# Second norm of a decoder layer on one core: the scale applied inside the output projection, the rest in eight pieces

## The chip, the cores and the metric

The kernel runs on one core of a Trainium2 chip. The time is device microseconds (us) of one execution. The engines in this text are PE (TensorE, the matrix engine; "PEld" is its weight load), DVE (VectorE), ACT (ScalarE), POOL (GpSimd) and SP (SyncE, which issues most transfers). Each engine works through its own instructions in order, and waits on semaphores that other engines raise.

## The reference

One inference step of one decoder layer, for 256 prompt positions and 8 sequences of 4 positions each, so T = 256 + 32 = 288 columns, with D_MODEL = 2048 and D_FF = 5632. Everything is float32. What matters here is the middle of the layer:

```python
mod = (jax.nn.silu(c) @ p['w_ada'] + p['b_ada']).reshape(bsz, 6, 1, D_MODEL)
shift1, scale1, gate1, shift2, scale2, gate2 = (mod[:, i] for i in range(6))
...
mix = jax.nn.sigmoid(gate_a) * o_a + jax.nn.sigmoid(gate_b) * o_b
x = x + gate1 * (mix @ p['w_out'])

h2 = _rmsnorm(x, p['norm2_g']) * (1 + scale2) + shift2
u = h2 @ p['w_up']
...
x = x + gate2 * (f @ p['w_down'])

def _rmsnorm(x, g):
    x32 = x.astype(jnp.float32)
    y = x32 * lax.rsqrt(jnp.mean(x32 * x32, axis=-1, keepdims=True) + RMS_EPS)
    return (y * g.astype(jnp.float32)).astype(x.dtype)
```

The modulation (shift, scale, gate) has one row for the prompt and one for each of the 8 sequences: 9 columns (NC).

## The kernel before

Activations lie transposed: channels on the 128 partitions, in 16 row tiles (KD) of 128 channels, and the 288 positions along the free dimension. So `xT`, the residual, is 128 x 16 x 288. A product of a float32 weight and a float32 activation is made from three passes in the format fp32r: each operand is split into a high part and a rest (`hi` and `lo`), and PE adds hi x hi, lo x hi and hi x lo into PSUM.

Weights come in slabs of 256 rows by 512 columns (`raw`, a ring of four). For each slab ACT writes `whi` (`hi`), DVE writes `wlo` (`lo`), and PE then does 24 matmuls: 2 row tiles x 4 column tiles x 3 passes. `whi` and `wlo` have two buffers each, so ACT may split slab s only once PE has used slab s-2 (`slab_used`). The next slab's transfer is issued when `slab_lo` shows that the ring's place is free.

The stages in order are za, rest, attention, merge, out (the output projection, 4 groups of 8 slabs), up (22 groups of 8 slabs) and down (4 groups of 22 slabs). At the end of each group of `out`, DVE multiplies the product by the gate and adds it to `xT` (`residual`, function `evac`: L1801, L1802 and L1807), and raises `out_added`. ACT squares the group's four row tiles (L917), and PE sums the squares over channels with a matmul against a constant (`means`). For the first three groups this sum lies between slabs of the last group. For the last group nothing is left to lie beside.

The second norm then runs so. ACT takes the root (L929), DVE the reciprocal (L1355). After that DVE goes in four quarters of four row tiles (`norm_h`): times the inverse root (L1360, 4 tiles in one instruction), then for each tile scale and shift of the 256 prompt columns (L1377) and the scale of the 32 sample columns (L1378), and at last the shift of the sample columns (L1381), which raises `h_normed`. ACT copies the quarter to `hhi` (`norm_hi`), and DVE subtracts that to get `hlo` (`norm_lo`, L1394). DVE's own order puts the next quarter's L1360 ahead of `norm_lo`, and for the third and fourth quarters a slab's `wlo` behind it. Before the first slab of `up` PE waits for `hlo` of the first quarter, before the third slab for the second quarter, and so on: every second slab has a wait (`products`, `normed_lo`).

The order of all this is the order in which each engine's program is written. There is no scheduler.

Of the kernel before, what the change touches and what calls it, by code (L numbers as in the profile page):

```python
# [31 lines left out]
P = 128  # L32
# [97 lines left out]
def build(nc, d):  # L130
    ctx = ExitStack()
    with ctx:  # L132
        def sem(name):
            return ctx.enter_context(nc.semaphore(name))
# [3 lines left out]
        def at(name, shape, off, dt=F32):  # L138
            return nc.alloc_sbuf_tensor_at(name, shape, dt, offset=base + off)
# [135 lines left out]

        top = zb + 2 * size(KF * T)

        ohi = at("ohi", [P, KA, T], o_h, F32R)
        olo = at("olo", [P, KA, T], o_h + size(KA * T), F32R)
        top = nc.sbuf_usable_end - base  # L280
# [50 lines left out]
        def bc(ap, shape):  # L331
            return ap.to_broadcast(shape)
# [112 lines left out]
        roped = sem("roped")  # L445
        kv_turned = sem("kv_turned")
        kv_rows = sem("kv_rows")
        kv_out = sem("kv_out")
# [94 lines left out]
        def _(sp):  # L543
# [176 lines left out]
            pages("cache_k", 1, keys_turned, lambda p: p + 1)  # L720
            sp.wait_ge(kv_rows, HB)
            for nat, po, so in ((knat, "k_prompt", "k_sample"), (vnat, "v_prompt", "v_sample")):
                sp.dma_start(d[po][0, :, :, :].rearrange("(c p) h f -> p c (h f)", p=P), nat[:, 0:2, :]).then_inc(kv_out, 16)
                sp.dma_start(d[so].rearrange("b t h f -> (b t) (h f)"), nat[0:NB * TS, 2, :]).then_inc(kv_out, 16)
# [6 lines left out]

            n0 = stages["merge"][0]
            sp.wait_ge(values_used, NB * NPG - 4)
            sp.wait_ge(kv_out, 64)
# [30 lines left out]
            sp.wait_ge(outputs_out, 16 * 8)  # L765
            sp.wait_ge(pstate_out, 16 * KA)
            sp.wait_ge(sstate_out, 16 * NB * KA)
            sp.wait_ge(kv_out, 64)


        def landed(name, g, s):
# [125 lines left out]
        def _(act):  # L897

            def copy(o, i, **k):
                return act.activation(o, i, ACT.Copy, **k)  # L900
# [30 lines left out]
            def norm_hi(u, name):  # L931

                first = G(0, None, 0)
                for q in range(4):
                    act.wait_ge(h_normed, 4 * u + q + 1)
                    copy(hhi[:, 4 * q:4 * q + 4, :], sqs[u][:, 4 * q:4 * q + 4, :]).then_inc(normed_hi, 1)
                    if q in (1, 2):
                        hi(name, first, q + 1)

            def ada_rows(n, bank):  # L940

# [298 lines left out]
            norm_hi(1, "up")  # L1240


            cb, w0 = pcol("conv_b"), pcol("conv_w0")
# [64 lines left out]
        def _(dve):  # L1308
# [53 lines left out]
            def norm_h(u, gname, shift, scale, name):  # L1362


                first = G(0, None, 0)
                for s in range(2):
                    lo(name, first, s)
                own(STT(gsc[:, :, :], mod[:, scale:scale + KD, :], 1.0,
                        bc(pcol(gname).unsqueeze(2), [P, KD, NC]), ALU.add, ALU.mult))
                if u:  # L1370
                    inverse_roots(u)
                    own(over_root(u, 0))
                for q in range(4):
                    if u and q:
                        own.wait()
                    for k in range(4 * q, 4 * q + 4):
                        own.inc(TS_(sqs[u][:, k, 0:TP], sqs[u][:, k, 0:TP], gsc[:, k, 0:1], mod[:, shift + k, 0:1], ALU.mult, ALU.add))  # L1377
                        own.inc(TTn(samp(sqs[u][:, k, TP:T]), samp(sqs[u][:, k, TP:T]), bc(gsc[:, k, 1:NC].unsqueeze(2), [P, NB, TS]), ALU.mult))  # L1378
                    own.wait()
                    for k in range(4 * q, 4 * q + 4):  # L1380
                        i = TTn(samp(sqs[u][:, k, TP:T]), samp(sqs[u][:, k, TP:T]), bc(mod[:, shift + k, 1:NC].unsqueeze(2), [P, NB, TS]), ALU.add)  # L1381
                    i.then_inc(h_normed, 1)
                    if u and q < 3:
                        own.inc(over_root(u, q + 1))
                    if q:
                        norm_lo(u, q - 1)
                    if q > 1:
                        lo(name, first, q)
                norm_lo(u, 3)

            def norm_lo(u, q):
                k4 = slice(4 * q, 4 * q + 4)
# [46 lines left out]
            norm_quarter(3)  # L1439
            norm_lo(0, 3)  # L1440

            def plain(name, evac, ends={}):


                ks = stages[name][1]

                def group(g):
                    for s in range(2 if g.first and name == "za" else 0, ks):
                        lo(name, g, s, 3 * P if name == "za" and g.i is None and g.c == 6 else CH)
                        if s == 1 and evac and not g.first:  # L1450
                            evac(g.prev())
                        if g.first and s in ends:
                            ends[s]()
                last = over(dve, stages[name][2], group)
                if evac:
                    evac(last)

            plain("za", None)

# [331 lines left out]
            def residual(name, gate, done, ends):  # L1791

                n0, ks, _ = stages[name]

                def evac(g):
                    b4 = 4 * g.parity
                    dve.wait_ge(slab_used, g.at(ks, n0 + ks))
                    for q in range(4):
                        kc = bass.ds(g.at(4, q), 1)
                        x = fl(xT[:, kc, :])  # L1800
                        STT(x[:, 0:TP], ps[:, b4 + q, 0:TP], mod[:, bass.ds(g.at(4, gate + q), 1), 0], x[:, 0:TP], ALU.mult, ALU.add)  # L1801
                        i = TTn(samp(rsd[:, q, :]), samp(ps[:, b4 + q, TP:T]),  # L1802
                                bc(mod[:, bass.ds(g.at(4, gate + q), 1), 1:NC].rearrange("p o b -> p (o b)").unsqueeze(2), [P, NB, TS]), ALU.mult)
# [7 lines left out]
                plain(name, evac, ends)  # L1811

            residual("out", 32, out_added, {1: lambda: merge_end(last_merge)})
            dve.wait_ge(out_added, 4)
            dve.wait_ge(ada_in_mod, ADA_G)
            norm_h(1, "norm2_g", 48, 64, "up")
            own(dve.memset(ext[:, :, 0:2], 0.0))
            dve.memset(cv[:, :, EPAD - 2:], 0.0).then_inc(zeroed, 1)

# [40 lines left out]
        def _(pe):  # L1860
# [583 lines left out]
            def turn_y(b):  # L2444
                q, mt = b // 3, b % 3
                w = M_ROWS[mt]
                pe.wait_ge(h_normed, 8 + q + 1)
# [57 lines left out]
```

## Time and profile before

| what | us |
|---|---|
| median of three runs | 2501.05 |
| lowest and highest of them | 2497.38 and 2502.79 |
| the profiled execution, its own time | 2494.79 |
| its span in the trace | 2493.0 |

The profiled execution is one more execution, with the hardware profiler. Its span runs from the first to the last instruction, and its own time is 1.79 us longer. The trace gives each instruction's start and duration, and for an engine that was idle, how long it was and what released it. Start times in this text are us from the span's start.

### The profile page before, as it was taken

What the parts mean: (1) busy time and instruction counts of PE and PEld (TensorE: products, weight loads), DVE (VectorE), ACT (ScalarE), POOL (GpSimd) and SP (SyncE); (2) the same over time, 40 slices, a digit from 0 to 9 for tenths busy, and PEclk for the clock granted to TensorE, in tenths of its full rate; (3) what the DMA queues carried; (4) which work ended last, traced back from release to release, by engine and by line L of the source; (5) the groups of instructions that cost most, each with busy time, mean ns of one, the idle gap of its engine ahead of it and who ended that gap; (6) DMA issues with size and microseconds to landing.
All of it is one profiled execution on the core that took longest, in us unless ns stands there. A gap on an engine that the chain in (4) does not pass through costs nothing. (4 is left out here: it accounts for less than half of the span.)

```text
span 2493.0 us, 49844 instructions
## 1 busy us (share of the span) xinstructions
PE 2355.2 (94%) x19856; PEld 2062.2 (83%) x19856; DVE 1111.5 (45%) x1757; ACT 955.5 (38%) x1391; POOL 105.3 (4%) x224
## 2 busy tenths in 40 slices
PE   6899989999999999978988999799999999999998
PEld 2279978878888788756656899699999999999998
DVE  1333354453544535424343454555554545544433
ACT  0134343342433424315333333345555455433333
POOL 0000010000100000000000000000000001000000
PEclk7999999999999999968898999899999999999999
DMA  8865445656656566566888545345555555555543
GB/s 254 299 212 163 145 150 179 198 180 190 183 167 196 181 188 186 173 210 228 291 297 311 165 157 161 110 144 166 163 168 162 166 166 163 168 164 164 164 145 120
DMA packets 322267, 461.06 MB, mean 185 GB/s; under 512 B 37073, under 2 KB 203747, under 8 KB 321635
## 3 DMA queue, kind: packets, MB, share of 16 engines
q1 hardware_dynamic: 314477, 450.39, 57.4%
q10 hardware_dynamic: 7634, 8.38, 1.0%
q8 instruction: 123, 2.02, 0.3%
q14 instruction: 33, 0.27, 0.0%
HBM read 442.83 MB, written 15.86 MB: 184 GB/s over the span
## 5 line engine op out<-in xcount | busy, mean ns | idle before, releaser
L900 ACT ACTIVATE whi<-raw 128x1024 fp32r<-128x1024 f32 x496 | 524.9, 1059 | 888.1 <-PE ps L1864 862.1
L1864 PE MATMUL ps<-hhi,whi 128*128 128x288 f32 x2752 | 836.2, 304 | 14.5 <-DVE hlo L1394 12.6
L1864 PE MATMUL ps<-hhi,wlo 128*128 128x288 f32 x2752 | 814.8, 296 | 0.0
L1864 PE MATMUL ps<-hlo,whi 128*128 128x288 f32 x2752 | 814.2, 296 | 0.0
L1350 DVE TENSOR_TENSOR wlo<-raw,whi 128x1024 fp32r<-128x1024 f32 x384 | 470.1, 1226 | 655.3 <-ACT whi L900 655.3
L1864 PEld LDWEIGHTS ps<-hhi,whi 128*128 128x128 f32 x2752 | 519.7, 189 | 59.2 <-issue 39.8
L1864 PEld LDWEIGHTS ps<-hlo,whi 128*128 128x128 f32 x2752 | 519.9, 189 | 1.2
L1864 PEld LDWEIGHTS ps<-hhi,wlo 128*128 128x128 f32 x2752 | 519.6, 189 | 0.0
L1864 PE MATMUL ps<-fhi,whi 128*128 128x288 f32 x704 | 208.3, 296 | 2.8 <-DVE wlo L1350 2.8
L1864 PE MATMUL ps<-fhi,wlo 128*128 128x288 f32 x704 | 208.0, 296 | 0.0
L1864 PE MATMUL ps<-flo,whi 128*128 128x288 f32 x704 | 207.6, 295 | 0.0
L1502 DVE TENSOR_TENSOR wlo<-raw,whi 128x1024 fp32r<-128x1024 f32 x112 | 136.7, 1221 | 102.8 <-ACT whi L900 102.6
L1864 PE MATMUL ps<-raw,scT 128*32 128x512 f32 x768 | 150.8, 647 | 31.2 <-DMA raw<-in_w_ada 30.6
L1864 PEld LDWEIGHTS ps<-fhi,whi 128*128 128x128 f32 x704 | 132.3, 188 | 3.7 <-DVE wlo L1350 3.5
L1864 PEld LDWEIGHTS ps<-flo,whi 128*128 128x128 f32 x704 | 132.3, 188 | 0.2
L1864 PEld LDWEIGHTS ps<-fhi,wlo 128*128 128x128 f32 x704 | 132.3, 188 | 0.0
L1864 PEld LDWEIGHTS ps<-raw,scT 128*32 128x32 f32 x768 | 21.1, 111 | 85.1 <-DMA raw<-in_w_ada 71.6
L900 ACT ACTIVATE kT<-ps 128x1024 f32<-128x1024 f32 x64 | 65.3, 1021 | 55.8 <-PE ps L2368 55.7
L2368 PE MATMUL ps<-cst,kpage 128*128 128x128 f32 x512 | 80.1, 312 | 6.9 <-DVE qz L1688 6.1
L2368 PEld LDWEIGHTS ps<-cst,kpage 128*128 128x128 f32 x512 | 68.9, 163 | 14.6 <-issue 6.5
L1864 PE MATMUL ps<-mhi,whi 128*128 128x288 f32 x256 | 76.5, 299 | 1.6 <-DVE wlo L1350 1.6
L1864 PE MATMUL ps<-mlo,whi 128*128 128x288 f32 x256 | 75.8, 296 | 0.0
(372 smaller groups left out, 2679.1 us busy)
## 6 DMA issues: line engine op xcount, KB each, us to landing
raw<-in_w_ada SPq DMA_DIRECT2D x192, 512.0 KB, 4.9
raw<-in_w_up SPq DMA_DIRECT2D x352, 256.0 KB, 2.9
raw<-in_w_in SPq DMA_DIRECT2D x160, 512.0 KB, 4.1
raw<-in_w_down SPq DMA_DIRECT2D x88, 512.0 KB, 3.8
kpage<-in_cache_k SPq DMA_DIRECT2D x64, 512.0 KB, 5.2
kpage<-in_cache_v SPq DMA_DIRECT2D x64, 512.0 KB, 5.0
raw<-in_w_out SPq DMA_DIRECT2D x32, 512.0 KB, 3.8
raw<-in_w_proj_a SPq DMA_DIRECT2D x16, 512.0 KB, 3.8
```

The costliest lines, as they stand in the source:

```text
L900: return act.activation(o, i, ACT.Copy, **k)
L1350: TTn(wlo[:, n % 2, :, 0:width], raw[:, n % 4, :, 0:width], whi[:, n % 2, :, 0:width].bitcast(F32), ALU.subtract).then_inc(slab_lo, 1)
L1502: TTn(wlo[:, n % 2, :, :], raw[:, r, :, :], whi[:, n % 2, :, :].bitcast(F32), ALU.subtract).then_inc(slab_lo, 1)
L1864: return pe.matmul(out, lhsT, rhs, start=start, stop=stop, **k)
L2368: i = pe.transpose(pbank(2 * (p % 2) + h // 4)[:, (h % 4) * P:(h % 4 + 1) * P], kpage[:, p, h * P:(h + 1) * P], ident)
```

## The change

It touches the stage `out`, the second norm and PE's waits in the first group of `up`.

- A new buffer `x2` holds the residual times the norm's gain and (1 + scale), without the inverse root. `gsc2` holds norm gain times (1 + scale). `scales2` makes it in the first group of `out`, after its fourth slab.
- `scaled_inputs` writes `x2`, eight instructions for a group's four row tiles. For groups 1 to 3 it runs in the next group after the fifth slab's `wlo`; for the last group it runs right after the residual is added.
- `sh2` holds the shift laid out to full width. `shifts` writes it, five instructions per group of `out`, after the seventh slab's `wlo`.
- The norm proper (`norm_h2`) has eight pieces of two row tiles: a multiplication of `x2` by the inverse root, a wait for it, an addition of `sh2` (both 128 x 576), and one piece later `hlo`. ACT's `hhi` copies are halved to match. `wlo` of the third slab comes behind the fifth piece, that of the fourth slab behind the seventh.
- PE waits for `normed_lo` before each slab of the first group of `up`, not before every second.
- The semaphore `kv_out` is gone; the four transfers that raised it now raise `outputs_out`, and SP's waits count them there.

The new buffers lie over ones that are read for the last time in the stage merge. The core of the diff:

```diff
+            def scaled_inputs(g):
+
+                dve.wait_ge(out_added, g.at(1, 1))
+                for q in range(4):
+                    kc = bass.ds(g.at(4, q), 1)
+                    x, y = (a[:, kc, :].rearrange("p o t -> p (o t)") for a in (xT, x2))
+                    TS_(y[:, 0:TP], x[:, 0:TP], gsc2[:, kc, 0], None, ALU.mult).then_inc(scaled, 1)
+                    TTn(samp(y[:, TP:T]), samp(x[:, TP:T]), bc(gsc2[:, kc, 1:NC].rearrange("p o b -> p (o b)").unsqueeze(2), [P, NB, TS]),
+                        ALU.mult).then_inc(scaled, 1)
+
+            def shifts(g):
+
+                k4 = bass.ds(g.at(4), 4)
+                m4 = bass.ds(g.at(4, 48), 4)
+                dve.tensor_copy(sh2[:, k4, 0:TP], bc(mod[:, m4, 0:1], [P, 4, TP])).then_inc(scaled, 1)
+                for q in range(4):
+                    dve.tensor_copy(samp(sh2[:, bass.ds(g.at(4, q), 1), TP:T].rearrange("p o t -> p (o t)")),
+                                    bc(mod[:, bass.ds(g.at(4, 48 + q), 1), 1:NC].rearrange("p o b -> p (o b)").unsqueeze(2), [P, NB, TS])).then_inc(scaled, 1)
...
+                inverse_roots(1)
+                dve.wait_ge(scaled, 4 * 13)
+                for i in range(8):
+                    k2 = slice(2 * i, 2 * i + 2)
+                    own(TTn(sqs[1][:, k2, :], x2[:, k2, :], bc(rstd[:, :].unsqueeze(1), [P, 2, T]), ALU.mult))
+                    TTn(sqs[1][:, k2, :], sqs[1][:, k2, :], sh2[:, k2, :], ALU.add).then_inc(h_normed, 1)
+                    if i:
+                        norm_lo2(i - 1)
+                    if i in (4, 6):
+                        lo(name, first, i // 2)
+                norm_lo2(7)
...
+                        if s == 4 and later and not g.first:
+                            later(g.prev())
+                        if s == 6 and later:
+                            shifts(g)
...
-                    if g.first and name in ("za", "up") and s % 2 == 0:
-                        pe.wait_ge(normed_lo, (4 if name == "up" else 0) + s // 2 + 1)
+                    if g.first and name == "up":
+                        pe.wait_ge(normed_lo, 4 + s + 1)
```

How the instructions stand in DVE's order is shown at two places. The first is the start of the second norm, from the reciprocal on. In the names `sq_73` is the norm's work buffer, `x_132` is x2 and `sh_134` is sh2. Before:

```order
L1355 RECIPROCAL rstd<-rms 128x288
L1360 TENSOR_TENSOR sq_73<-xT,rstd 128x1152
L1377 TENSOR_SCALAR sq_73<-sq_73,gsc,mod 128x256
L1378 TENSOR_TENSOR sq_73<-sq_73,gsc 128x32
...
L1381 TENSOR_TENSOR sq_73<-sq_73,mod 128x32 x4
L1360 TENSOR_TENSOR sq_73<-xT,rstd 128x1152
...
L1360 TENSOR_TENSOR sq_73<-xT,rstd 128x1152
L1394 TENSOR_TENSOR hlo<-sq_73,hhi 128x1152
```

And now:

```order
L1358 RECIPROCAL rstd<-rms 128x288
L1393 TENSOR_TENSOR sq_73<-x_132,rstd 128x576
L1394 TENSOR_TENSOR sq_73<-sq_73,sh_134 128x576
L1393 TENSOR_TENSOR sq_73<-x_132,rstd 128x576
L1394 TENSOR_TENSOR sq_73<-sq_73,sh_134 128x576
L1404 TENSOR_TENSOR hlo<-sq_73,hhi 128x576
...
L1404 TENSOR_TENSOR hlo<-sq_73,hhi 128x576
L1353 TENSOR_TENSOR wlo<-raw,whi 128x1024
```

The first `hlo` stood behind three L1360 and two quarters of small instructions, 27 in all; now it stands behind four instructions of half the width. The last two rows are the place of the third slab's `wlo`, behind the fourth `hlo`.

The second place is a group of `out` in DVE's loop, from the end of one group's residual to the next one's. Before:

```order
L1807 TENSOR_TENSOR xT<-xT,rsd 128x4x32
L1350 TENSOR_TENSOR wlo<-raw,whi 128x1024 x8
L1801 SCALAR_TENSOR_TENSOR xT<-ps,mod,xT 128x256
L1802 TENSOR_TENSOR rsd<-ps,mod 128x32
L1801 SCALAR_TENSOR_TENSOR xT<-ps,mod,xT 128x256
```

And now (the pair L1371 and L1372 comes four times):

```order
L1828 TENSOR_TENSOR xT<-xT,rsd 128x4x32
L1353 TENSOR_TENSOR wlo<-raw,whi 128x1024 x3
L1371 TENSOR_SCALAR x_132<-xT,gsc_133 128x256
L1372 TENSOR_TENSOR x_132<-xT,gsc_133 128x32
...
L1353 TENSOR_TENSOR wlo<-raw,whi 128x1024 x2
L1379 COPY sh_134<-mod 128x4x256
L1381 COPY sh_134<-mod 128x32 x4
L1353 TENSOR_TENSOR wlo<-raw,whi 128x1024 x3
```

The eight `wlo` that stood in a row now have 13 instructions between them, in two places.

## Rows read from the trace of the kernel before

**Rows 1.** The page: PE's busy time; then who PE waited for.
```profile
PE 2355.2 (94%) x19856; PEld 2062.2 (83%) x19856; DVE 1111.5 (45%) x1757; ACT 955.5 (38%) x1391; POOL 105.3 (4%) x224
...
PE ps L1864 <- DVE hlo L1394: 12.6, 1, 12.6
```

**Rows 2.** Stretches: length, busy time of each engine (instructions), PE's granted clock, DMA.
```profile
1414.00:1416.00 2.00, 0.45 (x5) 0.21 (x3) 2.00 (x5) 1.06 (x1) 0.00 (x0) 1.00 0.00 0
1416.00:1418.00 2.00, 2.00 (x15) 2.00 (x16) 1.05 (x1) 0.00 (x0) 0.00 (x0) 1.00 0.43 109
...
1619.40:1623.10 3.70, 3.65 (x15) 3.68 (x16) 3.67 (x14) 0.00 (x0) 0.00 (x0) 0.50 0.02 4
...
1640.00:2300.00 660.00, 659.07 (x4974) 658.84 (x4973) 326.46 (x350) 316.38 (x426) 48.48 (x130) 1.00 0.53 165
```

**Rows 3.** Timeline of PE: start, duration, instruction, times; in brackets idle before, releaser.
```profile
1603.07 3.74 PE L1864 MATMUL ps<-sq,cst 128*128 128x288 f32 x8 [3.75 <-ACT sq L917]
1619.45 0.58 PE L1864 MATMUL ps<-hhi,whi 128*128 128x288 f32 x1 [12.65 <-DVE hlo L1394]
...
1631.72 0.40 PE L1864 MATMUL ps<-hhi,whi 128*128 128x288 f32 x1 [0.76 <-DVE wlo L1350]
...
1635.02 0.29 PE L1864 MATMUL ps<-hhi,whi 128*128 128x288 f32 x1
```

**Rows 4.** Timeline of DVE from the last residual to the fifth slab's `wlo`.
```profile
1601.43 0.29 DVE L1807 TENSOR_TENSOR xT<-xT,rsd 128x128 f32<-128x128 f32 x1
1604.00 2.36 DVE L1350 TENSOR_TENSOR wlo<-raw,whi 128x1024 fp32r<-128x1024 f32 x2 [2.27 <-ACT whi L900]
...
1607.44 1.95 DVE L1355 RECIPROCAL rstd<-rms 128x288 f32<-128x288 f32 x1 [0.86 <-ACT rms L929]
1609.43 1.36 DVE L1360 TENSOR_TENSOR sq<-xT,rstd 128x1152 f32<-128x1152 f32 x1
1610.82 0.41 DVE L1377 TENSOR_SCALAR sq<-sq,gsc,mod 128x256 f32<-128x256 f32 x1
1611.15 0.18 DVE L1378 TENSOR_TENSOR sq<-sq,gsc 128x32 f32<-128x32 f32 x1
1611.25 0.41 DVE L1377 TENSOR_SCALAR sq<-sq,gsc,mod 128x256 f32<-128x256 f32 x1
...
1616.68 1.35 DVE L1360 TENSOR_TENSOR sq<-xT,rstd 128x1152 f32<-128x1152 f32 x1
1617.95 1.35 DVE L1394 TENSOR_TENSOR hlo<-sq,hhi 128x1152 fp32r<-128x1152 f32 x1
...
1625.80 1.23 DVE L1350 TENSOR_TENSOR wlo<-raw,whi 128x1024 fp32r<-128x1024 f32 x1 [1.72 <-ACT whi L900]
...
1633.00 1.22 DVE L1350 TENSOR_TENSOR wlo<-raw,whi 128x1024 fp32r<-128x1024 f32 x1
```

**Rows 5.** Timeline of DVE in a group of the stage out.
```profile
1530.99 1.23 DVE L1350 TENSOR_TENSOR wlo<-raw,whi 128x1024 fp32r<-128x1024 f32 x1 [1.96 <-ACT whi L900]
```

**Rows 6.** Timeline of DVE in the stage merge, and PE's idle time behind it.
```profile
1410.36 1.35 DVE L1768 TENSOR_TENSOR sgb<-gt,ps 128x1152 f32<-128x1152 f32 x1
...
1414.69 2.36 DVE L1350 TENSOR_TENSOR wlo<-raw,whi 128x1024 fp32r<-128x1024 f32 x2
...
1415.97 0.40 PE L1864 MATMUL ps<-yahi,whi 128*128 128x288 f32 x1 [1.55 <-DVE wlo L1350]
```

**Rows 7.** Groups by form (line, shapes, times, busy us, mean ns): two instructions of width 576.
```profile
L1661 DVE TENSOR_TENSOR qk<-qk,cst 128x576 f32<-128x576 f32 x8 | 6.0, 749 | 0.0
...
L900 ACT ACTIVATE fhi<-ff 128x576 f32 x20 | 13.3, 667 | 0.0
```

**Rows 8.** Timeline of ACT: the first two `hhi` copies and the third and fourth `whi`.
```profile
1613.17 1.16 ACT L900 ACTIVATE hhi<-sq 128x1152 fp32r<-128x1152 f32 x1 [5.84 <-DVE sq L1381]
...
1624.70 1.06 ACT L900 ACTIVATE whi<-raw 128x1024 fp32r<-128x1024 f32 x1 [6.74 <-PE ps L1864]
...
1627.88 1.06 ACT L900 ACTIVATE whi<-raw 128x1024 fp32r<-128x1024 f32 x1 [1.06 <-PE ps L1864]
```

More of the change, by code:

```diff
@@ L276, in build @@
         top = zb + 2 * size(KF * T)
+        x2 = at("x2", [P, KD, T], o_h)
+        gsc2 = at("gsc2", [P, KD, NC], zb)
+        sh2 = at("sh2", [P, KD, T], zb + size(KD * NC))
+        assert size(KD * NC) + size(KD * T) <= o_h - zb
         ohi = at("ohi", [P, KA, T], o_h, F32R)
@@ L447, in build @@
         kv_rows = sem("kv_rows")
-        kv_out = sem("kv_out")
+        scaled = sem("scaled")
         scores_done = sem("scores_done")
@@ L722, in _ @@
             for nat, po, so in ((knat, "k_prompt", "k_sample"), (vnat, "v_prompt", "v_sample")):
-                sp.dma_start(d[po][0, :, :, :].rearrange("(c p) h f -> p c (h f)", p=P), nat[:, 0:2, :]).then_inc(kv_out, 16)
-                sp.dma_start(d[so].rearrange("b t h f -> (b t) (h f)"), nat[0:NB * TS, 2, :]).then_inc(kv_out, 16)
+                sp.dma_start(d[po][0, :, :, :].rearrange("(c p) h f -> p c (h f)", p=P), nat[:, 0:2, :]).then_inc(outputs_out, 16)
+                sp.dma_start(d[so].rearrange("b t h f -> (b t) (h f)"), nat[0:NB * TS, 2, :]).then_inc(outputs_out, 16)
             pages("cache_v", 0, keys_turned, lambda p: NPG + p + 1)
@@ L733, in _ @@
             sp.wait_ge(values_used, NB * NPG - 4)
-            sp.wait_ge(kv_out, 64)
+            sp.wait_ge(outputs_out, 16 * 6)
             for g in range(4):
@@ L763, in _ @@
                 sp.dma_start(d["y_sample"][:, :, cols].rearrange("b t f -> (b t) f"), ynat[0:NB * TS, 2, cols]).then_inc(outputs_out, 16)
-            sp.wait_ge(outputs_out, 16 * 8)
+            sp.wait_ge(outputs_out, 16 * 12)
             sp.wait_ge(pstate_out, 16 * KA)
             sp.wait_ge(sstate_out, 16 * NB * KA)
-            sp.wait_ge(kv_out, 64)
         def landed(name, g, s):
@@ L929, in norm_sums, with norm_hi @@
                 act.activation(rms[:, :], pbank(0)[:, 0:T], ACT.Sqrt, bias=c("eps_rms")).then_inc(rms_done, 1)
-            def norm_hi(u, name):
+            def norm_hi(name):
                 first = G(0, None, 0)
[L934 to L938, printed above, removed]
+                for i in range(8):
+                    act.wait_ge(h_normed, 4 + i + 1)
+                    copy(hhi[:, 2 * i:2 * i + 2, :], sqs[1][:, 2 * i:2 * i + 2, :]).then_inc(normed_hi, 1)
+                    if i in (3, 5):
+                        hi(name, first, (i + 1) // 2)
             def ada_rows(n, bank):
@@ L1239, in _ @@
             norm_sums(1)
-            norm_hi(1, "up")
+            norm_hi("up")
             cb, w0 = pcol("conv_b"), pcol("conv_w0")
@@ L1360, in over_root, with norm_h2 @@
                 return TTn(sqs[u][:, k4, :], xT[:, k4, :], bc(rstd[:, :].unsqueeze(1), [P, 4, T]), ALU.mult)
-            def norm_h(u, gname, shift, scale, name):
+            def scaled_inputs(g):
[13 more added lines that the diff above has]
+                                    bc(mod[:, bass.ds(g.at(4, 48 + q), 1), 1:NC].rearrange("p o b -> p (o b)").unsqueeze(2), [P, NB, TS])).then_inc(scaled, 1)
+            def norm_h2(name):
                 first = G(0, None, 0)
@@ L1367, in norm_h, with norm_lo2 @@
                     lo(name, first, s)
[L1368 to L1389, printed above, removed]
+                inverse_roots(1)
+                dve.wait_ge(scaled, 4 * 13)
+                for i in range(8):
+                    k2 = slice(2 * i, 2 * i + 2)
[6 more added lines that the diff above has]
+                norm_lo2(7)
+            def norm_lo2(i):
+                k2 = slice(2 * i, 2 * i + 2)
+                dve.wait_ge(normed_hi, 4 + i + 1)
+                TTn(hlo[:, k2, :], sqs[1][:, k2, :], hhi[:, k2, :].bitcast(F32), ALU.subtract).then_inc(normed_lo, 1)
             def norm_lo(u, q):
@@ L1440, in _, with plain @@
             norm_lo(0, 3)
-            def plain(name, evac, ends={}):
+            def plain(name, evac, ends={}, later=None):
                 ks = stages[name][1]
@@ L1456, in plain @@
                     evac(last)
+                if later:
+                    later(last)
             plain("za", None)
@@ L1810, in evac, with scales2 @@
                         TTn(yg[:, k4, :], xT[:, k4, :], bc(pcol("normf_g")[:, k4].unsqueeze(2), [P, 4, T]), ALU.mult).then_inc(h_normed, 1)
-                plain(name, evac, ends)
-            residual("out", 32, out_added, {1: lambda: merge_end(last_merge)})
+                plain(name, evac, ends, scaled_inputs if name == "out" else None)
+            def scales2():
+                dve.wait_ge(ada_in_mod, ADA_G)
+                own(STT(gsc2[:, :, :], mod[:, 64:64 + KD, :], 1.0, bc(pcol("norm2_g").unsqueeze(2), [P, KD, NC]), ALU.add, ALU.mult))
+            residual("out", 32, out_added, {1: lambda: merge_end(last_merge), 3: scales2})
             dve.wait_ge(out_added, 4)
-            dve.wait_ge(ada_in_mod, ADA_G)
-            norm_h(1, "norm2_g", 48, 64, "up")
+            norm_h2("up")
             own(dve.memset(ext[:, :, 0:2], 0.0))
@@ L1955, in products @@
                         pe.wait_ge(*needs[s])
-                    if g.first and name in ("za", "up") and s % 2 == 0:
-                        pe.wait_ge(normed_lo, (4 if name == "up" else 0) + s // 2 + 1)
+                    if g.first and name == "up":
+                        pe.wait_ge(normed_lo, 4 + s + 1)
+                    if g.first and name == "za" and s % 2 == 0:
+                        pe.wait_ge(normed_lo, s // 2 + 1)
                     for kt in range(2):
@@ L2446, in turn_y @@
                 w = M_ROWS[mt]
-                pe.wait_ge(h_normed, 8 + q + 1)
+                pe.wait_ge(h_normed, 12 + q + 1)
                 if b < 7:
```

## The prediction

> **What bounds the kernel now.** I read the page first: PE is busy for 2355.2 us of a span of 2493.0, and the longest single wait of PE outside the start is 12.6 us for the first `hlo` of the second norm [rows 1]. In the stage up behind it PE is busy 659.07 of 660.00 us at full clock [rows 2]. So what counts is when up reaches its even pace: every us by which that comes earlier is kept, and work on DVE and ACT elsewhere is free as long as PE does not wait for it.
>
> PE's timeline shows the place in detail [rows 3]. The sum of squares of the last group starts at 1603.07 and takes 3.74, so it ends at 1606.81; then PE is idle for 12.65 and starts on up at 1619.45. It waits once more, 0.76 before the fourth slab at 1631.72, and from the fifth slab at 1635.02 on it runs through. That 1635.02 is my mark: I ask when the fifth slab starts after the change.
>
> DVE's timeline shows why [rows 4]. The reciprocal ends at 1609.39. From there until the first `hlo` at 1617.95 DVE works without a pause: three instructions of 1152 columns, and two quarters of pairs of 0.43 each (1610.82 to 1611.25). DVE sets the time here, by its order and its sum.
>
> **What is moved into the stage out.** All of it lies beside PE's work. A group of out has DVE idle for 1.96 before each `wlo` [rows 5].
>
> `scaled_inputs`: four pairs of one 128x256 and one 128x32 instruction. The nearest rows are the pairs it replaces, 0.43 each, so 1.7 at most. `shifts`: one copy of 128x1024, which I bound from above by the `wlo` of the same size, 1.23, and four copies of 32 columns that follow at 0.10 (1611.15 to 1611.25), so about 1.6 [rows 4]. How much shorter they may be doesn't matter, as a block that fits costs nothing. Both fit in the 1.96, and there is more cover than that: in merge DVE puts 4.33 between two `wlo` (1410.36 to 1414.69) and PE waits 1.55 for it [rows 6], so about 2.8 is free at one place. Cost 0. `scales2` (one instruction of 0.3 that has only changed its place) also 0. With the cover gone, each place would cost its length less 2.8.
>
> For the last group `scaled_inputs` follows the residual, which ends at 1601.72. DVE was idle then for 2.27 until `wlo` at 1604.00, and another 0.86 before the reciprocal [rows 4]. 1.7 fits: the reciprocal stays at 1607.44. The means, the root and the reciprocal are not touched, so the path is the same until 1609.43.
>
> SP's waits move from one semaphore to another at the same points and for the same transfers, and the ring's transfers hang on `wlo` as before. PE's waits per slab instead of per second slab have nothing queued behind them but PE's own matmuls. Both 0.
>
> **The norm itself, from 1609.43.** A `TENSOR_TENSOR` of 576 takes 0.75 [rows 7]. Two such in a row that do not wait for each other start closer: at 1152 columns the duration is 1.35 and the distance 1.27 (1616.68 to 1617.95) [rows 4], so I take 0.67 for 576. Where the next waits for the one before, 0.03 is added to the full duration (1.36 from 1609.43, next at 1610.82), so 0.78. A piece is a multiplication (0.78) and an addition (0.67), 1.45; its `hlo` is 0.67 more.
>
> The first `hlo` stands behind two pieces: 1609.43 + 2.90 = 1612.33, and ends at 1613.08. Its `hhi` is there: ACT's copy of 576 takes 0.67 [rows 7], from 1610.99 to 1611.66. PE started 0.15 after `hlo` ended (1619.30 to 1619.45), so it now starts at 1613.23, which is 6.2 earlier.
>
> This isn't the gain, as DVE has to feed the following slabs. In order:
> - Third slab's `wlo`: behind five pieces and four `hlo`, 7.25 + 2.68, so at 1619.36. Its `whi` waits for PE to end the first slab. That was 5.25 after PE's start (1619.45 to 1624.70) [rows 8], with PE at half clock for 3.7 of it [rows 2]. PE has been idle here for 6.4, and I expect the same start, so `whi` at 1618.48, done at 1619.54, `wlo` at 1619.58 to 1620.81. That is in time: PE ends its second slab at 1621.6.
> - Fourth slab's `wlo`: 1.14 later, then two pieces and two `hlo` (4.24): 1624.96 to 1626.19. PE has ended the third slab at 1624.7 and waits some 1.6.
> - Fifth slab's `wlo`: 1.14, the last piece (1.45) and two `hlo` (1.34) give 1628.89. The last `hlo` waits 0.15 for ACT, the two memsets take 0.07, and the fifth `whi`, which stands behind the last `hhi` on ACT, makes it 0.24 later still: 1629.35, done 1630.57. PE goes on at 1630.6, after another wait of 1.1.
>
> So the fifth slab starts at 1630.62 where it was 1635.02, 4.4 earlier. A first matmul after a wait costs 0.1 more (0.40 against 0.30) [rows 3], which the fifth slab now has: **4.3 us gained**. The same from PE's side: 6.2 at the start, less 2.7 of new waits, plus the 0.76 that was there. From the fifth slab on ACT and DVE are ahead again: PE takes 3.2 for a slab, and `whi` and `wlo` in a row 2.3.
>
> The profiled execution's 2494.79 becomes 2490.5. The median of the runs lies 6.26 above that execution, so I forecast a median of 2501.05 - 4.3 = **2496.8**. That is 0.17%. About 0.2%, or 5.0 us, is what a measurement can tell from no change, and the three runs of before themselves spread over 5.4.
>
> **A rule weighed.** In line, halving an instruction from 1152 to 576 adds little: 0.07 over pure streaming at both widths, by my reading of rows 4. The Trainium skill ("VectorE: DVE Perf Modes", section "The TRN2 errata") says that an operation from SBUF pays a fixed latency per instruction, exposed between instructions, and advises tiles of 512 elements or more. If the whole of an instruction's duration stood between starts, the 16 transitions that I put at 0.67 would be 0.75. The trace's 1.27 against 1.35 speaks against that for 1152, and no row shows it for 576 in line.
>
> **The rivals.**
>
> *PE sets the pace.* If DVE's pieces were faster than by these rows (or their waits shorter), the two new waits of PE would vanish, and the gain would be 6.2 + 0.76 = 6.9: profiled 2487.9, median 2494.1. For it: only the unseen overlap at 576. Against it: all rows of `TENSOR_TENSOR` agree with one column per 1.04 ns, and DVE's sum is 2.7 too long.
>
> *No overlap between the pieces*, the result of the rule above: 16 times 0.08, 1.3 less, gain 3.0: median 2498.1.
>
> *The clock falls again.* PE has just come to 2.4 GHz when the waits of 1.6 and 1.1 come. If they send it back to 1.2 GHz for as long as at the start, 15 matmuls at 0.24 instead of 0.13 cost 1.6, so the gain is 2.7: median 2498.4. Against it: after a wait of 1.55 in merge the clock stayed at 1.00 [rows 2]. For it: that stretch had been at full clock for long, this one has not.
>
> *The cover in out is too thin* (the slower side). Seven places in out get a block on DVE (three `scaled_inputs`, four `shifts`), with addresses that depend on the loop. Each costs its length less 2.8. From 3.4 us a block (twice my bound) on, the seven eat up the 4.3; at 4.2 a block the kernel is 9.8 - 4.3 = 5.5 slower: median 2506.6. The rows allow it only if a broadcast copy of 1024 or the address work takes two or three times what similar instructions take. The residual's instructions in the same loop show nothing like it.
>
> **How the numbers follow.** Forecast (DVE paces, gain 3.4 to 5.4): 0.64, of which 0.18 comes out beyond 5.0 by the length of the pieces or the scatter of the runs. PE paces: 0.14. No overlap: 0.07. Clock: 0.09. Thin cover: 0.06. So faster by over 0.2%: 0.18 + 0.14 = 0.32; within: 0.46 + 0.07 + 0.09 = 0.62; slower: 0.06. Range: from 2494.1 of the first rival to 2498.4 of the clock, both widened by the 2.7 by which single runs lie off the middle: 2491.4 to 2501.1.
>
> **What would show it.** Right: PE's idle time before up near 6.4 instead of 12.65; DVE without a pause from 1609.4 to 1629 but for three waits of 0.1 to 0.3; two waits of PE for `wlo`, about 1.6 and 1.1; starts of the pieces 0.78 and 0.67 apart; the group of out as long as before. Wrong: a wait of PE for `wlo` in out where a new block stands; the reciprocal later than 5.7 after the last residual's end; granted clock under 1.00 behind the fourth slab; a fifth slab that does not start 23 to 25 after the end of the sum of squares (my sum: 1630.6 - 1606.8 = 23.8; before, 28.2).

## The result, and the profile after

| | before | after |
|---|---|---|
| median of the runs, us | 2497.38 (2488.74 to 2502.79, 11 runs) | 2487.87 (2484.84 to 2494.83, 11 runs) |
| profiled execution, us | 2494.79 | 2490.32 |
| its span, us | 2493.0 | 2488.7 |
| mean granted clock | 0.967 | 0.968 |

The ratio of after to before is 0.9974, with a 95% interval of 0.9962 to 0.9987: faster by 0.26%, or 6.5 us (3.2 to 9.5). Both the gain that was forecast, 4.3, and the measured one lie in that interval, but the measured median lies 8.9 below the forecast of 2496.8 and below its range, whose lower end was 2491.4. The reasons are in different places, so I take the mechanism first.

The page of after, first part, and its waits of PE for DVE (they answer to [rows 1]; columns of a wait: total us, times, longest):

```profile
PE 2353.9 (95%) x19856; PEld 2058.9 (83%) x19856; DVE 1118.6 (45%) x1777; ACT 955.8 (38%) x1395; POOL 105.4 (4%) x224
...
PE ps L1888 <- DVE wlo L1353: 13.2, 11, 1.6
...
PE ps L1888 <- DVE hlo L1404: 6.4, 1, 6.4
```

The wait for `hlo` is halved, from 12.6 to 6.4. The wait for `wlo` shows where some of that went. PE's timeline has the places; this one answers to [rows 3]:

```profile
1603.30 3.86 PE L1888 MATMUL ps<-sq,cst 128*128 128x288 f32 x8 [3.75 <-ACT sq L920]
1613.55 0.58 PE L1888 MATMUL ps<-hhi,whi 128*128 128x288 f32 x1 [6.38 <-DVE hlo L1404]
...
1626.40 0.40 PE L1888 MATMUL ps<-hhi,whi 128*128 128x288 f32 x1 [1.51 <-DVE wlo L1353]
...
1630.80 0.40 PE L1888 MATMUL ps<-hhi,whi 128*128 128x288 f32 x1 [0.94 <-DVE wlo L1353]
```

The last residual starts 0.24 later than in the trace of before, so all these places are to be read 0.24 earlier when they are held against it. PE starts on up 6.1 us earlier, then waits twice, before the fourth and the fifth slab. The fifth slab starts at 1630.80, or 1630.56 on the clock of before, where it was 1635.02: 4.46 earlier.

DVE's timeline of after, from the scaled inputs of the last group to the fifth slab's `wlo`, answers to [rows 4]:

```profile
1603.09 0.35 DVE L1371 TENSOR_SCALAR x<-xT,gsc 128x256 f32<-128x256 f32 x1
1603.36 0.18 DVE L1372 TENSOR_TENSOR x<-xT,gsc 128x32 f32<-128x32 f32 x1
1604.21 2.36 DVE L1353 TENSOR_TENSOR wlo<-raw,whi 128x1024 fp32r<-128x1024 f32 x2 [0.67 <-ACT whi L903]
...
1607.74 1.95 DVE L1358 RECIPROCAL rstd<-rms 128x288 f32<-128x288 f32 x1 [1.17 <-ACT rms L932]
1609.72 0.76 DVE L1393 TENSOR_TENSOR sq<-x,rstd 128x576 f32<-128x576 f32 x1
1610.52 0.76 DVE L1394 TENSOR_TENSOR sq<-sq,sh 128x576 f32<-128x576 f32 x1
1611.19 0.75 DVE L1393 TENSOR_TENSOR sq<-x,rstd 128x576 f32<-128x576 f32 x1
1611.98 0.76 DVE L1394 TENSOR_TENSOR sq<-sq,sh 128x576 f32<-128x576 f32 x1
1612.65 0.75 DVE L1404 TENSOR_TENSOR hlo<-sq,hhi 128x576 fp32r<-128x576 f32 x1
...
1619.73 1.23 DVE L1353 TENSOR_TENSOR wlo<-raw,whi 128x1024 fp32r<-128x1024 f32 x1
...
1625.13 1.22 DVE L1353 TENSOR_TENSOR wlo<-raw,whi 128x1024 fp32r<-128x1024 f32 x1
...
1629.52 1.23 DVE L1353 TENSOR_TENSOR wlo<-raw,whi 128x1024 fp32r<-128x1024 f32 x1
```

From 1609.72 to the fifth slab's `wlo` DVE stands still nowhere for as much as 0.1 us but around the two memsets. Starts are 0.80 apart where the next instruction waits for the one before (1609.72 to 1610.52), and 0.67 where it doesn't (1610.52 to 1611.19, 1611.98 to 1612.65). It is still DVE's order and sum that set when PE gets its slabs.

The clock, in windows of after (columns as in [rows 2]):

```profile
1613.30:1616.90 3.60, 3.35 (x14) 3.38 (x15) 3.53 (x6) 0.84 (x2) 0.00 (x0) 0.50 0.02 5
1624.60:1626.50 1.90, 0.39 (x4) 0.16 (x2) 1.90 (x3) 0.66 (x1) 0.00 (x0) 1.00 0.00 0
1626.50:1629.60 3.10, 3.10 (x24) 3.10 (x24) 2.87 (x7) 1.64 (x2) 0.00 (x0) 1.00 0.52 169
1629.60:1631.00 1.40, 0.46 (x3) 0.22 (x3) 1.14 (x1) 1.05 (x1) 0.00 (x0) 1.00 0.00 0
1640.00:2300.00 660.00, 659.07 (x4974) 658.84 (x4973) 325.82 (x349) 315.07 (x425) 48.47 (x130) 1.00 0.53 165
```

The first slab runs at half clock, as before. Through both new waits the clock stays at 1.00, and from 1640 on PE is as busy as it was.

Last, a group of out on DVE, which answers to [rows 5]:

```profile
1529.18 0.35 DVE L1371 TENSOR_SCALAR x<-xT,gsc 128x256 f32<-128x256 f32 x1
1529.44 0.19 DVE L1372 TENSOR_TENSOR x<-xT,gsc 128x32 f32<-128x32 f32 x1
...
1531.22 1.23 DVE L1353 TENSOR_TENSOR wlo<-raw,whi 128x1024 fp32r<-128x1024 f32 x1 [0.51 <-ACT whi L903]
...
1535.55 0.69 DVE L1379 COPY sh<-mod 128x1024 f32<-128x1024 f32 x1
1536.16 0.43 DVE L1381 COPY sh<-mod 128x32 f32<-128x32 f32 x4
1537.60 1.23 DVE L1353 TENSOR_TENSOR wlo<-raw,whi 128x1024 fp32r<-128x1024 f32 x1 [1.01 <-ACT whi L903]
```

Where DVE was idle for 1.96 before a `wlo`, the blocks now stand, and it is still idle for 0.51 and 1.01. So `scaled_inputs` takes 1.45 of DVE's time and `shifts` 0.95. PE does not notice. From the first copy into `mhi`, ACT's high part of merge's result (1412.34 in before, 1412.59 in after), to the last residual, PE's waits for `wlo` come to the same total, in before and then in after:

```profile
PE ps L1864 <- DVE wlo L1350: 6.2, 4, 1.6
...
PE ps L1888 <- DVE wlo L1353: 6.2, 4, 1.6
```

### The profile page after: what moved, and what is told of

The parts are those of the page before. It is cut to its first block and busy times, and to the rows that moved or that the text cites. A ratio compares the mean times of both kernels' runs of the same rounds, so it can differ in the third digit from the quotient of the medians.

```text
span 2488.7 us, 49872 instructions
## 1 busy us (share of the span) xinstructions
PE 2353.9 (95%) x19856; PEld 2058.9 (83%) x19856; DVE 1118.6 (45%) x1777; ACT 955.8 (38%) x1395; POOL 105.4 (4%) x224
```

## Two measures: the runs, and a stretch within the trace

The kernels of this study differ from each other only in the stage out and in the start of up. So besides the runs I read a **stretch** in each trace: from the start of the last residual's addition to the first `ynat` instruction (it writes the output tile), 11 to 12 us from the end. For before it starts at 1601.43 (first line of [rows 4]) and ends with this line of DVE's timeline:

```profile
2481.80 4.03 DVE L1856 TENSOR_SCALAR ynat<-ps,rinv 128x512 f32<-128x512 f32 x6
```

That is 880.37 us. In after:

```profile
1601.67 0.29 DVE L1828 TENSOR_TENSOR xT<-xT,rsd 128x128 f32<-128x128 f32 x1
...
2477.70 4.03 DVE L1880 TENSOR_SCALAR ynat<-ps,rinv 128x512 f32<-128x512 f32 x6
```

That is 876.03, so the trace puts the change at 4.34 us.

| kernel | last residual | stretch | against before | PE idle before up | ratio of the runs (95%) |
|---|---|---|---|---|---|
| before | 1601.43 | 880.37 | | 12.65 | |
| n_before | 1609.31 | 880.34 | 0.0 | 12.64 | 1.0002 (0.9988 to 1.0016) |
| after | 1601.67 | 876.03 | -4.3 | 6.38 | 0.9974 (0.9962 to 0.9987) |
| n_after | 1596.62 | 875.99 | -4.4 | 6.38 | 0.9986 (0.9974 to 0.9999) |
| p_outonly | 1595.26 | 880.55 | +0.2 | 12.64 | 1.0005 (0.9991 to 1.0019) |
| p_four | 1601.28 | 877.71 | -2.7 | 9.39 | 0.9989 (0.9969 to 1.0009) |
| p_eight | 1601.26 | 880.09 | -0.3 | 7.47 | 0.9995 (0.9977 to 1.0014) |
| j_inter | 1604.81 | 873.02 | -7.3 | 6.38 | 0.9968 (0.9955 to 0.9981) |
| w_after | 1602.79 | 875.75 | -4.6 | filled | 0.9974 (0.9958 to 0.999) |
| w_inter | 1600.54 | 871.99 | -8.4 | 1.04 | 0.9968 (0.9953 to 0.9984) |
| w_first | 1601.99 | 871.07 | -9.3 | filled | 0.9982 (0.9969 to 0.9995) |
| w_best | 1606.30 | 874.65 | -5.7 | filled | 0.9981 (0.9965 to 0.9997) |
| r_inter | 1600.22 | 871.98 | -8.4 | 1.04 | 0.9975 (0.9956 to 0.9994) |
| r_first | 1604.33 | 871.05 | -9.3 | filled | 0.9963 (0.9947 to 0.9978) |

The two traces of one kernel agree in the stretch within 0.04 us, while their last residuals lie 7.9 (before) and 5.0 us (after) apart. From the first `mhi` copy to the last residual all kernels take 189.07 to 189.19, and from the first `ynat` to the end 10.9 to 12.0. So nearly all of the scatter arises ahead of that copy. There the kernels differ only in the semaphore of four transfers. The clock may have a part in it: over the first 200 us the granted clock was 0.91 in before and 0.87 in n_before, whose copy comes 7.9 later. What sets it, and whether it is all, stays open.

A stretch says nothing of what lies outside it, and so nothing of the work put into out. For that the 189.07 to 189.19 stand, and the runs for the rest.

## The experiments

**Before and after once more, and the work in out alone.** n_before and n_after are the two kernels unchanged. p_outonly keeps what the change puts into out, and leaves the norm, ACT's copies and PE's waits as before. All diffs from here on are against after, and `...` marks what is left out:

```diff
...
-            norm_h2("up")
+            dve.wait_ge(scaled, 4 * 13)
+            norm_h(1, "norm2_g", 48, 64, "up")
...
```

> The kernel before, unchanged, measured against itself. Theory (scatter): single runs of this kernel spread over some 14 us, so the ratio should be 1.000 with an interval of about 0.1% on either side; the median may lie anywhere from 2493 to 2501. Rival (the first three runs were all from a slow stretch of the chip and mean nothing for another day): the median of this job lies 3 us or more below 2501.

> The changed kernel, unchanged, measured again with five rounds. Theory (the gain is what the trace shows, 4.3 us, and the 6.5 of the first ratio holds 2 us of scatter): ratio about 0.9983, 4 to 5 us. Rival (the change gains 2 us or more elsewhere, which a single profile does not show): ratio 0.9975 or lower, 6 us or more. In the trace the fifth slab of up starts 28 us after the last residual in the kernel before and 24 us after it here, in this execution as in the first.

> The work in the stage out alone: x2, sh2 and gsc2 are made there, but the norm is the old one with its own scale and shift (so x2 and sh2 are not used). Theory (the blocks in out are covered): no time, within 1 us of the kernel before, no wait of PE for wlo in out beyond the 1.6 that is there. Rival (thin cover): a wait of PE behind the blocks, and the span longer by over 2 us.

n_before had a median of 2494.88 over 12 runs, and the 32 runs of before beside it 2494.74. n_after had 2490.61, a gain of 0.14%, or 3.5 us (0.2 to 6.5). The trace's 4.3 lies in both intervals for the change. The median of n_before lies where both its theory (2493 to 2501) and its rival (3 or more below 2501) have it. p_outonly came out at 2493.51 and its stretch at 880.55. In it, too, the time from `mhi` to the last residual is 189.09 (189.09 and 189.08 in before, 189.08 and 189.07 in after), and PE's waits for `wlo` there 6.2. So the work in out costs no more than 0.2 us, and by itself gains nothing. Ahead of merge only the runs speak, and their ratio of 1.0005 (0.9991 to 1.0019) can't tell 2 us from nothing.

**The wait turned into an order.** If the two later waits of PE come from DVE's order, DVE needn't be faster to remove them. j_inter is after with one slab split per piece, on ACT and DVE, instead of one per two pieces (the loops of up start two slabs later to match):

```diff
-                    if i in (3, 5):
-                        hi(name, first, (i + 1) // 2)
+                    if i in (3, 4, 5, 6):
+                        hi(name, first, i - 1)
...
-                    if i in (4, 6):
-                        lo(name, first, i // 2)
+                    if i in (4, 5, 6, 7):
+                        lo(name, first, i - 2)
```

> The changed kernel with wlo of slabs three to six of up laid between the pieces, one behind each of the pieces five to eight, on ACT the same for whi. Theory (after the change DVE's order, not its sum, makes PE wait 1.5 and 0.9 before slabs four and five): with one piece (2.1) and one wlo (1.15) per slab DVE needs 3.3 for a slab of PE's 3.2, so both waits go, and PE is 2.4 us earlier from the fifth slab on: 6.7 us faster than the kernel before. Rival (DVE's sum bounds it, whatever the order): the waits move to later slabs and the gain over the changed kernel is under 1 us.

The stretch is 873.02, 3.0 below after and 0.6 better than the 6.7 expected. PE still starts after 6.38 of idle time, and no wait for `wlo` or `hlo` follows. In DVE's timeline of j_inter one round is:

```profile
1622.89 1.23 DVE L1353 TENSOR_TENSOR wlo<-raw,whi 128x1024 fp32r<-128x1024 f32 x1
1624.04 0.75 DVE L1393 TENSOR_TENSOR sq<-x,rstd 128x576 f32<-128x576 f32 x1
1624.82 0.76 DVE L1394 TENSOR_TENSOR sq<-sq,sh 128x576 f32<-128x576 f32 x1
1625.50 0.75 DVE L1404 TENSOR_TENSOR hlo<-sq,hhi 128x576 fp32r<-128x576 f32 x1
1626.17 1.22 DVE L1353 TENSOR_TENSOR wlo<-raw,whi 128x1024 fp32r<-128x1024 f32 x1
```

It takes 3.28, and PE takes 3.18 for a slab; DVE starts the row with enough lead. With the same instructions the whole of the later waits is gone. It was order, not sum.

**How much is due to the number of pieces, and how much to the arithmetic?** p_four has the new arithmetic in four pieces of four row tiles. p_eight has the old arithmetic in eight pieces, and none of the work in out.

```diff
-                for i in range(8):
-                    k2 = slice(2 * i, 2 * i + 2)
+                for i in range(4):
+                    k2 = slice(4 * i, 4 * i + 4)
...
```

```diff
-                    own(TTn(sqs[1][:, k2, :], x2[:, k2, :], ...
-                    TTn(sqs[1][:, k2, :], sqs[1][:, k2, :], sh2[:, k2, :], ALU.add).then_inc(h_normed, 1)
+                    own(TTn(sqs[1][:, k2, :], xT[:, k2, :], ...
+                    for k in (2 * i, 2 * i + 1):
+                        own.inc(TS_(... gsc ..., mod ..., ALU.mult, ALU.add))
+                        own.inc(TTn(samp(...), ..., ALU.mult))
+                    own.wait()
+                    for k in (2 * i, 2 * i + 1):
+                        j = TTn(samp(...), ..., ALU.add)
+                    j.then_inc(h_normed, 1)
...
```

> Scale and shift prepared in out as in the changed kernel, but the norm in four pieces of four row tiles and PE's wait before every second slab, as before. I read the stretch from the last residual (its 128x128 addition) to the first instruction that writes ynat at the end: 880.4 us in two profiles of the kernel before, 876.0 in two of the changed kernel. Theory (DVE's order and sum set the start of the fifth slab): a piece is 1.38 + 1.27, the first hlo stands behind two of them, so PE starts up 3.2 earlier than before; the fifth slab comes 2.7 earlier, so the stretch is 877.7. Rival (the halving is all that counts, since PE's first wait is the one that is seen): the stretch stays above 879.5.

> The other part alone: eight pieces of two row tiles with PE's waits slab by slab, but the old arithmetic (scale and shift tile by tile in the norm, nothing prepared in out). Theory (sum of DVE's work): PE starts up some 5 us earlier than before, since the first hlo stands behind less, but each piece is 2.0 instead of 1.45, so DVE's sum until the fifth wlo is 4 us more than in the changed kernel and only 0.5 of the gain is left: the stretch is 879.9. Rival (the start of up is what counts): the stretch follows the start and is 875.5 to 877.

p_four: 877.71. p_eight: 880.09. PE's timeline of p_eight is the telling one:

```profile
1614.17 0.58 PE L1897 MATMUL ps<-hhi,whi 128*128 128x288 f32 x1 [7.47 <-DVE hlo L1412]
...
1629.56 0.40 PE L1897 MATMUL ps<-hhi,whi 128*128 128x288 f32 x1 [2.84 <-DVE wlo L1353]
```

Smaller pieces alone shorten PE's wait before up by 5.2 us and save 0.3 in the end: without work taken from DVE the time comes back as waits further on. The old arithmetic costs 1.98 a piece here (p_eight, DVE: `L1395` at 1609.32, then at 1611.30) and the new one 1.46 (after: 1611.19, then the `hlo` at 1612.65). The new arithmetic in four pieces gains 2.7 (p_four), and going on to eight pieces with it another 1.7. So the halving is worth 0.3 by itself and 1.7 on top of the new arithmetic. By the runs neither kernel is clear of no change; these shares come from the stretch.

**The clock at the first slab.** In after PE is idle for 6.4 and then does its first slab at half clock. w_after fills the gap with 28 multiplications of constants into an unused bank, whose result nobody reads:

```diff
             means(1, 3)
+            warm(28, 7)
...
+            def warm(n, bank):
+                for _ in range(n):
+                    mm(pbank(bank)[:, 0:P], c("mean"), cst[:, 0:P])
```

> The changed kernel with 28 matmuls of a constant on PE (into a bank that nobody reads) between the sum of squares and up, so that PE is not idle there for 6.4 us and should begin up at 2.4 GHz. Theory (DVE paces): the first slab takes 3.2 instead of 5, but PE then waits longer for the third slab's wlo; at most 0.3 us is gained: stretch 875.7 to 876.0. Rival (the half clock costs its full 1.6 us): stretch 874.4.

The stretch is 875.75, 0.3 below after. In windows of w_after the clock is full for up's first slab (compare 0.50 above):

```profile
1614.40:1618.00 3.60, 3.60 (x29) 3.59 (x28) 3.53 (x6) 0.76 (x2) 0.00 (x0) 1.00 0.00 0
```

PE got through the slab in 3.3 us instead of 4.8 and gave it back, as its timeline of w_after shows:

```profile
1621.88 0.41 PE L1888 MATMUL ps<-hhi,whi 128*128 128x288 f32 x1 [0.84 <-DVE wlo L1353]
...
1627.28 0.40 PE L1888 MATMUL ps<-hhi,whi 128*128 128x288 f32 x1 [1.94 <-DVE wlo L1353]
...
1631.67 0.40 PE L1888 MATMUL ps<-hhi,whi 128*128 128x288 f32 x1 [0.94 <-DVE wlo L1353]
```

These are 3.7 us of waits instead of 2.5. Of the 0.3, at least 0.2 isn't even due to the filling: the sum of squares ahead of it happened to take 3.62 instead of 3.86, and the root starts 5.30 after the last residual instead of 5.53. In after, the half clock is hidden behind DVE. The rival, that it costs its full time, falls.

**Both together.** w_inter is j_inter with the filling, and with 14 such multiplications ahead of the last sum of squares as well.

> The kernel with wlo between the pieces (stretch 873.0) and such matmuls in both of PE's idle times: 14 between the last matmul of out and the sum of squares, 28 after it; PE's wait for the last residual before the sum is left out, as it is implied by the wait for the squares. Theory: the sum of squares takes 2.1 instead of 3.9, which is on the path, 1.7 gained; the first slab of up takes 3.2 instead of 5, of which 0.7 to 1.0 is kept, as DVE's third wlo then comes last. Stretch 870.3 to 870.6, 10 us less than before, ratio about 0.996. Rival (the matmuls delay the sum or the first slab): stretch over 872.

The stretch is 871.99, 1.4 to 1.7 us above what I expected. The sum of squares at full clock took 2.21 instead of 3.86, but the root came only 0.8 earlier. ACT's timeline of w_inter shows what was late instead:

```profile
1600.87 1.17 ACT L920 ACTIVATE sq<-xT 128x1152 f32<-128x1152 f32 x1 [11.53 <-DVE xT L1828]
1601.94 1.99 ACT L903 ACTIVATE whi<-raw 128x1024 fp32r<-128x1024 f32 x2
1603.94 1.28 ACT L932 ACT_TABLE_LOAD   x1
1605.24 0.50 ACT L932 ACTIVATE rms<-ps,cst 128x288 f32<-128x288 f32 x1
```

The root has no idle time in front of it: it stands behind two splits of weights and a table load. That accounts for 0.9 of the miss. The rest is the first slab. It took 1.6 less than in j_inter, of which 0.7 to 1.0 was to be kept, and 0.2 was (the stretch is 1.0 below that of j_inter, 0.8 of it by the earlier root). PE waits 0.83 before the third slab, and then takes 3.27 instead of 3.18 for each of four slabs, which is DVE's pace.

w_first is w_inter with what can be moved taken out of the root's way. The first two `whi` go ahead of the squares, on ACT:

```diff
...
+            first_slabs("up")
             act.wait_ge(out_added, 4)
             norm_sums(1)
...
```

and on DVE the first `wlo` goes ahead of the last residual in the same way.

> As the kernel with wlo between the pieces and constant matmuls in PE's idle times (stretch 872.0), but ACT makes whi of up's first two slabs before the last group's squares and not behind them, and DVE the first wlo before the last residual. Theory (of the 1.7 us that the sum of squares gained at full clock, 0.85 was lost because ACT's table load, behind two whi, then came last before the root): the root starts 4.2 to 4.4 us after the last residual's start instead of 4.7, the reciprocal with it, and the stretch is 871.1 to 871.5. Rival (something else holds the root, or the table load can't move): stretch stays 872.0.

ACT's timeline of w_first:

```profile
1602.31 1.17 ACT L920 ACTIVATE sq<-xT 128x1152 f32<-128x1152 f32 x1 [1.29 <-DVE xT L1828]
1603.50 1.28 ACT L930 ACT_TABLE_LOAD   x1
1605.78 0.50 ACT L930 ACTIVATE rms<-ps,cst 128x288 f32<-128x288 f32 x1 [1.00 <-PE ps L1888]
```

Now the root waits for PE again. It starts 3.79 after the residual's last addition instead of 4.70 (w_inter) or 5.53 (after, 1607.20 less 1601.67). The stretch is 871.07, as expected, and 9.3 us less than before.

**One step too far.** One wait of PE (0.83, before the third slab) was left. w_best is w_first with each `wlo` of the row one piece earlier on DVE, while ACT's `whi` stay in their places, and a fifth slab in the row on both. This diff is against w_first:

```diff
-                    if i in (4, 5, 6, 7):
-                        lo(name, first, i - 2)
+                    if i in (3, 4, 5, 6, 7):
+                        lo(name, first, i - 1)
```

> The same, and wlo of slabs three to seven of up one piece earlier, behind the pieces four to eight. Theory (DVE's order delays the third slab by 0.83, PE's last wait there): that wait goes, DVE waits about 1 us for whi instead, later slabs arrive just in time: stretch 870.4 to 870.8. Rival (DVE's sum is what counts, its idle 1 us is paid back later): stretch not under that of the sister kernel by more than 0.2.

The stretch is 874.65, 3.6 more than w_first: a miss by 4. DVE's timeline of w_best:

```profile
1621.59 1.23 DVE L1352 TENSOR_TENSOR wlo<-raw,whi 128x1024 fp32r<-128x1024 f32 x1 [1.03 <-ACT whi L903]
1622.73 0.75 DVE L1391 TENSOR_TENSOR sq<-x,rstd 128x576 f32<-128x576 f32 x1
1623.52 0.76 DVE L1392 TENSOR_TENSOR sq<-sq,sh 128x576 f32<-128x576 f32 x1
1624.19 0.75 DVE L1402 TENSOR_TENSOR hlo<-sq,hhi 128x576 fp32r<-128x576 f32 x1
1625.98 1.23 DVE L1352 TENSOR_TENSOR wlo<-raw,whi 128x1024 fp32r<-128x1024 f32 x1 [1.03 <-ACT whi L903]
```

and ACT's:

```profile
1624.31 0.69 ACT L903 ACTIVATE hhi<-sq 128x576 fp32r<-128x576 f32 x1 [2.76 <-DVE sq L1392]
1624.90 1.04 ACT L903 ACTIVATE whi<-raw 128x1024 fp32r<-128x1024 f32 x1
```

A round now takes 4.39 instead of 3.28. ACT makes `hhi` of a piece as soon as DVE has it (1623.52 and 0.76), and `whi` only behind it. DVE reaches `wlo` too early and waits 1.03 for that `whi`, with the next piece queued behind it, for which ACT's next `hhi` waits. The two engines wait for each other once a round, five times, and PE waits 0.93 four times, as 4.39 is more than its 3.18.

**w_inter and w_first once more.** By the runs, w_inter (mean 2486.6) was 4 us better than w_first (2490.9), against the stretch. They had been run at different times, so both were run again side by side.

> w_inter once more, beside w_first on the same chip, because their runs came out the wrong way round: the stretch from the last residual to the first output of the profiled execution was 871.96 in w_inter and 871.11 in w_first, but the mean of the runs was 2486.6 (11 runs) against 2490.9 (12 runs). The theory that only the stretch differs expects the stretch at 871.9 to 872.1 again and a mean about 0.9 us above that of w_first, 2490.9 to 2487 or so, both 8 to 9 us below before (ratio near 0.9966). The rival, that w_first loses 4 to 5 us somewhere ahead of its last residual, expects this one 3 to 4 us below w_first again.

> w_first once more. By the stretch alone: stretch at 871.1, mean of the runs 0 to 2 us below that of the kernel beside it, ratio to before near 0.9962. By the rival (something ahead of the residual costs it 4 to 5 us): mean 3 to 4 us above the kernel beside it, ratio near 0.998 as before, and the time from the first mhi to the last residual, 189.1 in all kernels so far, does not show it, since it would lie further ahead.

The stretches repeat: 871.98 and 871.05. The means are 2492.1 (r_inter) and 2489.9 (r_first), now in the order of the stretches; the before beside them had a mean of 2498.9. The rival needed r_inter 3 to 4 below r_first. So it falls: w_first has no such cost ahead of the residual, and w_inter's 2486.6 was scatter, of the runs or between sets: the medians of before alone range from 2494.7 to 2499.2 over five sets, on at least four chips, so only kernels of one set are to be compared. By the stretch w_first is the best version here. Its ratio is 0.9982 in one set and 0.9963 (0.9947 to 0.9978) in the other. The stretch gives 0.9963.

## Why the prediction was right in its mechanism and wrong in its number

**The step that failed is the base**: "The median of the runs lies 6.26 above that execution, so I forecast a median of 2501.05 - 4.3". The 2501.05 was the median of three runs. Those three lay high: the eight further runs of before taken beside after have a median of 2495.2 and brought that of all eleven to 2497.38, and over the 135 runs of before in this study it is 2495.6. Only 21 of the 135 are at 2501.05 or above. With 2495.6 the same sum gives 2491.3, and the 23 runs of after and n_after have a median of 2490.3. So of the 8.9 by which the forecast was off, 5.4 is the base. The other 3.4 is mostly the scatter of after's own eleven runs: 2487.87 lies 2.4 below the median of the 23, and the 1.0 that is left is within what such medians vary. On a base of 2495.6 the range would have run from 2486.0 to 2495.6 and held the result. The profiled execution was forecast at 2490.5 and came out at 2490.32; that it is so close is chance, as its last residual happened to stand within 0.24 of that of before.

**The range was too narrow for the same reason.** It was widened by 2.7, half the spread of three runs. The standard deviation of single runs is 4.7, so by an estimate from the 135 runs medians of three lie between 2492 and 2500 eight times in ten, and medians of eleven still scatter by 1.8: after had 2487.87 in one set and n_after 2490.61 in the next.

The steps of the sum, against the trace of after (0.24 taken off):

- Work in out covered, cost 0: 189.08 from merge to the last residual against 189.09, and PE's waits there 6.2 in both. The bounds of 1.7 and 1.6 were 1.45 and 0.95.
- Reciprocal not moved: it starts 0.06 later, 1607.74 - 0.24 = 1607.50 against 1607.44.
- Pieces of 0.78 and 0.67, `hlo` of 0.67: 0.79 to 0.80, 0.67 and 0.67.
- PE starts up at 1613.23: 1613.31. Idle time 6.4: 6.38.
- `wlo` of the third, fourth and fifth slab at 1619.58, 1624.96 and 1629.35: 1619.49, 1624.89 and 1629.28.
- Two waits of PE, 1.6 and 1.1: 1.51 and 0.94.
- Fifth slab at 1630.62: 1630.56. Gain 4.3: 4.3 in this pair of stretches, 4.35 in the other.

The rivals: **PE sets the pace** fell, as DVE was the one waited for, and the price of that is now known: j_inter, where PE does set it, gains 7.3 where 6.9 was put down. **No overlap between the pieces** fell with the starts 0.67 apart. The Trainium skill ("VectorE: DVE Perf Modes", section "The TRN2 errata") lets a fixed latency be exposed between instructions; the whole of it is not exposed here, since an instruction of 0.75 is followed by the next after 0.67. **The clock falls again** fell with 1.00 through both waits. **Too thin cover in out** fell with p_outonly.

On the sign: I gave 0.62 to "within 0.2%" as the sum is 0.17%. The two sets gave 0.26% and 0.14%. The stretch says 0.17%, close to the border, and the runs made here don't tell one side from the other.

## What to carry to other kernels

Before a change of a few us is forecast as an absolute time, ask how good the base is: three runs that spread over 5 us don't fix a median to 2. If the change lies behind the part that scatters, read a stretch between two marks in the trace; here it repeats within 0.04 us where totals need dozens of runs. Then look separately at what lies outside it. When PE waits for the engine that feeds it, follow that engine's order until the even pace is reached: the first wait shortened by 6.3 was worth 4.3, by 5.2 in p_eight 0.3, and one order of the same instructions gave 3 us more. Place each feeding step just behind what it needs; placed ahead of its producer (w_best), it holds up all that is queued behind it.

## What the runs showed of the hardware that I had not expected

- The copy of a broadcast, 128x1024 in fp32, takes 0.69 where a `TENSOR_TENSOR` of that size takes 1.23. The Trainium skill ("VectorE: DVE Perf Modes", section "Mode 2×_2P") says that an instruction with one tensor input can read through both ports. I had bounded the copy by the `TENSOR_TENSOR`; by the rule it would have been about half. The trace agrees, with a broadcast as input too.
- The 128x256 `TENSOR_SCALAR` with one factor takes 0.35; the one with factor and addend took 0.41 [rows 4].
- A few multiplications of constants keep the clock up. In w_inter, with 14 of them ahead, the sum of squares takes 2.21 instead of 3.86, and the granted clock stays at 1.00 through the gap with 28, on which PE spends 6.41 us. It was worth something only where PE was what was waited for: 0.8 at the sum of squares, 0.2 at the first slab.
- ACT's table load, 1.28 us, was hidden behind the sum of squares in all kernels but w_inter and r_inter. There the root starts 0.02 after the load ends.
